# One block for the projections of the delta rule's gate and of the attention, with the finish of the delta rule beside it

## The diff under test

The stages of the delta rule and of the attention become one. The delta rule's part ends with its scan. The attention's part begins with one block that projects five chunks, two of the gate and then three of q, k and v, with two raw weight buffers and six PSUM banks. The finish of the delta rule runs in the same block (`finish_beside`): squares and root on ScalarE between its first and second weight copy; gate times gain on GpSimd behind the subtract of the third chunk; the transposes of one tile ahead of each of the jobs 16 to 20 (counted from 0) on TensorE, into the two PSUM banks that are left; the copies into `yT[1]` on ScalarE behind the copies of the same jobs. `O` is now allocated outside the stage, and the attention writes its transposed rows `yT[2]` into the same memory.

```diff
-                for b, build in enumerate((stage_mlstm, stage_deltanet, stage_attention)):
-                    yT[b] = sb(mix, f"yT{b}", [P, 4, TOK])
-                    with stage():
-                        build(l)
+                yT[0] = sb(mix, "yT0", [P, 4, TOK])
+                with stage():
+                    stage_mlstm(l)
+                yT[1] = sb(mix, "yT1", [P, 4, TOK])
+                g_O = sb(mix, "g_O", [P, NT, 512])
+                yT[2] = g_O[:, :, :].rearrange("p t e -> p (t e)").rearrange("p (h s) -> p h s", h=4)
+                with stage():
+                    stage_deltanet(l, g_O)
+                    stage_attention(l, g_O)
...
                             G.tensor_tensor(Wl[:, :, :], W[:, :, :], Wh[:, :, :], ALU.subtract).then_inc(lo, 1)
+                            if "gpsimd_after" in beside:
+                                beside["gpsimd_after"](pool, n, evA)
...
                         if not begun:
                             weights_hi(0)
+                        if "scalar_first" in beside:
+                            beside["scalar_first"](act)
...
+        def finish_beside(l, scope, O, gate, evacuated):
...
+            TR_AT, EV_AT = 16, 16
+
+            def sync(sp):
+                sp.dma_start(g[:, :], A["g_norm_g"][l, None, :].to_broadcast([P, DH])).then_inc(s_in, 16)
+
+            def scalar_first(act):
+                for t in range(NT):
+                    S.activation(sq[:, 4 * t:4 * t + 4, :], Oh[:, 4 * t:4 * t + 4, :], ACT.Square).then_inc(s_sq, 1)
+                act.wait_ge(s_ms, 1)
+                S.activation(ms[:, :], ms[:, :], ACT.Sqrt).then_inc(s_rt, 1)
+
+            def scalar(act, i):
+                if EV_AT <= i < EV_AT + NT:
+                    t = i - EV_AT
+                    act.wait_ge(s_tr, t + 1)
+                    S.activation(yT[1][:, :, t * P:(t + 1) * P], v4(pb[6 + t % 2][:, :]), ACT.Copy).then_inc(s_ev, 1)
...
+            def gpsimd_after(pool, n, evA):
+                if n == 2:
+                    pool.wait_ge(s_in, 16)
+                    for t in range(NT):
+                        pool.wait_ge(evA, evacuated(t))
+                        G.tensor_tensor(v4(gate[:, t, :]), v4(gate[:, t, :]), g[:, None, :].to_broadcast([P, 4, DH]), ALU.mult).then_inc(s_gg, 1)
+
+            def tensor_at(pe, i):
+                if TR_AT <= i < TR_AT + NT:
+                    t = i - TR_AT
+                    pe.wait_ge(s_y, t + 1)
+                    if t >= 2:
+                        pe.wait_ge(s_ev, t - 1)
+                    for h in range(4):
+                        last = tr(pb[6 + t % 2][:, h * P:(h + 1) * P], O[:, t, h * P:(h + 1) * P], ident)
+                    last.then_inc(s_tr, 1)
...
-                    project("aproj", [(A["w_in"], O_AQ + CW * n) for n in range(3)],
-                            [(n, "rows", t, None, [(a[:, t, CW * n:CW * n + CW], 0, CW)], 1.0) for n in range(3) for t in range(NT)])(
-                                l, *weight_buffers(wst, "a"))
+                    gz = sb(wst, "g_z", [P, NT, 512])
+                    beside = finish_beside(l, wst, g_O, gz, lambda t: NT + t + 1)
+                    project("zaproj", [(A["w_in"], O_GZ + CW * n) for n in range(2)] + [(A["w_in"], O_AQ + CW * n) for n in range(3)],
+                            [(n, "rows", t, None, [(gz[:, t, CW * n:CW * n + CW], 0, CW)], ACT.Silu) for n in range(2) for t in range(NT)] +
+                            [(2 + n, "rows", t, None, [(a[:, t, CW * n:CW * n + CW], 0, CW)], 1.0) for n in range(3) for t in range(NT)], beside, 6)(
+                                l, *weight_buffers(wst, "a", 2))
...
-                with ExitStack() as fst:
-                    gz = sb(fst, "g_z", [P, NT, 512])
-                    with ExitStack() as wst:
-                        project("gz", [(A["w_in"], O_GZ + CW * n) for n in range(2)],
-                                [(n, "rows", t, None, [(gz[:, t, CW * n:CW * n + CW], 0, CW)], ACT.Silu) for n in range(2) for t in range(NT)])(
-                                    l, *weight_buffers(wst, "gz"))
-                    finish_mixer(1, l, O, gz, A["g_norm_g"], DH)
```

More of the change, by code:

```diff
@@ L939, in _, with vector @@
                             last.then_inc(s_tr, 1)
+        def finish_beside(l, scope, O, gate, evacuated):
+            s_in, s_gg, s_sq, s_ms, s_rt, s_y, s_tr, s_ev = [sem(f"fin_{n}") for n in (
+                "gain_in", "gate_gained", "squared", "mean_square", "root", "gated", "transposed", "evac")]
+            sq = sb(scope, "fin_sq1", [P, NT * 4, DH])
+            g = sb(scope, "fin_g1", [P, DH])
+            ms = sb(scope, "fin_ms1", [P, NT * 4])
+            Oh = O[:, :, :].rearrange("p t (h e) -> p (t h) e", h=4)
+            TR_AT, EV_AT = 16, 16
[11 more added lines that the diff above has]
+                    S.activation(yT[1][:, :, t * P:(t + 1) * P], v4(pb[6 + t % 2][:, :]), ACT.Copy).then_inc(s_ev, 1)
+            def vector(dve, evA):
+                link = chain("dve", dve)
+                for t in range(NT):
+                    dve.wait_ge(s_sq, t + 1)
+                    last = V.tensor_reduce(ms[:, 4 * t:4 * t + 4], sq[:, 4 * t:4 * t + 4, :], AX.X, ALU.add)
+                link(last)
+                V.tensor_scalar(ms[:, :], ms[:, :], 1.0 / DH, EPS, ALU.mult, ALU.add).then_inc(s_ms, 1)
+                dve.wait_ge(s_rt, 1)
+                link(V.reciprocal(ms[:, :], ms[:, :]))
+                for t in range(NT):
+                    dve.wait_ge(s_gg, t + 1)
+                    for h in range(4):
+                        hs = slice(h * DH, (h + 1) * DH)
+                        last = V.scalar_tensor_tensor(out=O[:, t, hs], in0=O[:, t, hs], scalar=ms[:, 4 * t + h:4 * t + h + 1], in1=gate[:, t, hs],
+                                                      op0=ALU.mult, op1=ALU.mult)
+                    last.then_inc(s_y, 1)
+            def gpsimd_after(pool, n, evA):
+                if n == 2:
+                    pool.wait_ge(s_in, 16)
+                    for t in range(NT):
+                        pool.wait_ge(evA, evacuated(t))
[6 more added lines that the diff above has]
+                        pe.wait_ge(s_ev, t - 1)
+                    for h in range(4):
+                        last = tr(pb[6 + t % 2][:, h * P:(h + 1) * P], O[:, t, h * P:(h + 1) * P], ident)
+                    last.then_inc(s_tr, 1)
+            return dict(sync=sync, scalar_first=scalar_first, scalar=scalar, vector=vector, gpsimd_after=gpsimd_after, tensor_at=tensor_at)
@@ L942, in program, with stage_attention @@
         QW, KVW = AH * ADH, AKV * ADH
         NQK = AH + AKV
-        def stage_attention(l):
+        def stage_attention(l, g_O):
             (a_small, a_ctx, a_sq, a_ms, a_rt, a_nrm, a_rp, a_kv, a_dup, a_trq, a_evq, a_trk, a_evk, a_sc, a_msk, a_nm, a_df, a_ex, a_es, a_pt,
@@ L1184, in program, with stage_deltanet @@
         TCONV = TOK + 2
-        def stage_deltanet(l):
+        def stage_deltanet(l, O):
             (g_cw, g_cwt, g_cwe, g_pad, g_eps, g_cv, g_si, g_sq, g_ss, g_sr, g_ri, g_rb, g_nr, g_ktr, g_kte, g_vte,
@@ L1196, in stage_deltanet @@
             with ExitStack() as st:
-                O = sb(st, "g_O", [P, NT, 512])
                 tokens = st.enter_context(ExitStack())
```

## The computation

```python
o = _rms(o_f + _flip(o_b), norm_g) * jax.nn.silu(gz.reshape(B, T, G_HEADS, G_DH))   # finish of the delta rule
q = _rms(aq.reshape(B, T, A_HEADS, A_DH), qn_g)                                     # start of the attention
k = _rms(ak.reshape(B, T, A_KV, A_DH), kn_g)
merged = g_m * (y_m @ p['w_br_m']) + g_g * (y_g @ p['w_br_g']) + g_a * (y_a @ p['w_br_a'])
```

## Baseline

| | us |
|---|---|
| median of three runs (6373.34 to 6383.69) | 6374.29 |
| the profiled execution, its own time | 6365.49 |
| its span in the profile | 6363.8 |
| TensorE matmul busy | 5171.6 (81%) |
| VectorE busy | 3347.7 (53%) |
| ScalarE busy | 1393.7 (22%) |
| GpSimd busy | 3245.6 (51%) |

### Its profile

The page is one execution under the profiler, slowest core; times in us unless marked ns, Lnnn a source line. Parts: engine busy times, 40 slices in busy tenths (PEclk is TensorE's granted clock), DMA queues, the critical chain, the costliest instruction groups (busy, mean ns, idle before and its releaser), DMA issues. The chain is left out here.

```text
span 6363.8 us, 68841 instructions
## 1 busy us (share of the span) xinstructions
PE 5171.6 (81%) x24692; PEld 3523.5 (55%) x24692; DVE 3347.7 (53%) x7413; ACT 1393.7 (22%) x3128; POOL 3245.6 (51%) x3114
## 2 busy tenths in 40 slices
PE   6878867995888888888769788779958888888887
PEld 5767766993444444443257677669934444444432
DVE  3354525127666666666333545251276666666663
ACT  2131223112222222122122311231112222222221
POOL 2122320225777777777621223202257777777775
PEclk8888988998999999999978888879989999999999
DMA  4310011219999999999933100112199999999998
GB/s 141 119 42 7 1 34 40 70 50 323 408 403 407 404 401 405 392 406 397 356 131 113 42 8 1 34 48 70 53 341 407 403 407 406 395 405 398 404 395 348
DMA packets 507247, 1530.52 MB, mean 241 GB/s; under 512 B 57347, under 2 KB 155603, under 8 KB 504597
## 3 DMA queue, kind: packets, MB, share of 16 engines
q0 software_dynamic: 369536, 1342.48, 53.7%
q1 hardware_dynamic: 134708, 181.44, 8.5%
q10 hardware_dynamic: 2656, 2.11, 0.1%
HBM read 1520.75 MB, written 5.09 MB: 240 GB/s over the span
## 5 line engine op out<-in xcount | busy, mean ns | idle before, releaser
L2039 PE MATMUL pb<-vb,x_diags 128*128 128x512 f32 x5120 | 2496.4, 611 | 624.0 <-DMA vb<-in_p_v,x_idx 609.5
L1836 DVE CUSTOM_DVE_ANT_0 ub<-ub,h 128x1024 f32<-128x1024 f32 x1280 | 1567.2, 1225 | 1064.7 <-DMA ub<-in_p_u,x_idx 1053.9
L2039 PEld LDWEIGHTS pb<-vb,x_diags 128*128 128x128 f32 x5120 | 873.3, 189 | 1524.0 <-issue 1298.8
L1775 POOL DMA_INDIRECT ub<-in_p_u,x_idx x1280 | 1293.1, 1010 | 485.1 <-issue 362.3
L1775 POOL DMA_INDIRECT vb<-in_p_v,x_idx x1280 | 1282.7, 1002 | 409.4 <-issue 250.2
L2005 PEld LDWEIGHTS pb<-h2T,Wq 128*128 128x128 f32 x2560 | 458.8, 192 | 503.4 <-issue 500.7
L1959 ACT ACTIVATE x_diags<-identity,x_coefs 128x128 f32<-128x128 f32 x1280 | 415.5, 392 | 547.9 <-PE pb L2039 493.6
L2005 PE MATMUL pb<-h2T,Wq 128*128 128x128 f32 x2560 | 470.3, 275 | 2.3 <-DMA Wq<-in_p_wq 1.5
L237 PE MATMUL pb<-e_Whi,hS_hi 128*128 128x256 f32 x1280 | 381.3, 298 | 27.6 <-DVE e_Wlo L1657 27.6
L238 PE MATMUL pb<-e_Wlo,hS_hi 128*128 128x256 f32 x1280 | 359.5, 281 | 0.0
L239 PE MATMUL pb<-e_Whi,hS_lo 128*128 128x256 f32 x1280 | 359.0, 280 | 0.0
(11 more groups left out here) (397 smaller groups left out, 7901.8 us busy)
## 6 DMA issues: line engine op xcount, KB each, us to landing
adaW<-in_ada_w SPq DMA_DIRECT2D x40, 1024.0 KB, 10.7
e_Wg<-in_w_in SPq DMA_DIRECT2D x24, 1024.0 KB, 7.4
ub<-in_p_u,x_idx POOLq DMA_INDIRECT x1280, 6.6
vb<-in_p_v,x_idx POOLq DMA_INDIRECT x1280, 6.6
m_W<-in_w_in SPq DMA_DIRECT2D x16, 1024.0 KB, 5.7
Wq<-in_p_wq SPq DMA_DIRECT2D x8, 2048.0 KB, 19.7
g_W<-in_w_in SPq DMA_DIRECT2D x12, 1024.0 KB, 5.4
yT<-in_ada_w SPq DMA_DIRECT2D x8, 1024.0 KB, 5.5
```

Source lines behind the costliest of these rows:

```text
L1775: G.indirect_dma_start(ring[:, n % RING, :], None, table, bass.IndirectOffsetOnAxis(ap=idx[:, i % LIVE, s:s + 1], axis=0)).then_inc(in_[n ...
L1836: V.tensor_tensor_reduce(out=ub[:, n % RING, :], in0=ub[:, n % RING, :], in1=h2[:, t, :], scale=1.0, scalar=0.0, op0=ALU.mult, op1=ALU.add ...
L2039: last = mm(pb[2 * (t % 2) + j][:, :], diag[:, n % DRING, :], vb[:, n % RING, 512 * j:512 * j + 512], start=(h == 0 and s == 0), stop=(h = ...
```

## On the chip

The edit saved 0.66% of the run time.

| | before, us | after, us |
|---|---|---|
| median of five runs each | 6374.65 (6373.34 to 6383.69) | 6333.42 (6328.61 to 6347.91) |
| the profiled execution | 6365.49 | 6329.91 |
| its span | 6363.8 | 6328.2 |

The ratio is 0.9934, with an interval of 0.9915 to 0.9953: the change makes the kernel 41 us faster, where 57 were forecast. The median is 16 us above the forecast of 6317 and inside its range. In a later comparison, on chip 0, the same pair gave medians of 6334.43 (four runs) and 6390.66 (seven), 56 us apart, with a ratio of 0.9905 (0.9876 to 0.9935). What the change itself did, and what else differed, has to be told apart first.

The account below looks back on a forecast made before the run. The prediction took TensorE where fed, and elsewhere a serial line of small steps, as the bound. Removing 36.5 and 36.2 us, less 7.8 a layer, won 57.1 us: 6317 us on the 6374.3 median, range 6298 to 6343.

Parts of the forecast that it names:

- the two gaps: Between delta rule and attention's projection, before and after the gate's products: TensorE mostly idle in a serial line; would close.
- 36.35: Between last gate row and attention's first row: 36.5 us less in layer 1, 36.2 in layer 2.
- Gain vector ahead of the weights: SP's queue, before the first weight load: costs 0.5 us a layer, bounds 0.35 to 2.9.
- Transposes: TensorE, between the block's products: twenty transposes, 0.44 us for each four, 2.2 us a layer.
- Semaphores and table load: Attention's stage end and ScalarE's root: 63 more clears cost 4.9 us, one more table load 0.2, per layer.
- the delta rule's stage end: Between delta rule and attention's next weight load: 6.3 us removed in layer 1, with 72 semaphores cleared there.
- No drain at the table load: ScalarE, before attention's root: the sum left out the skill's drain, which would add 2.8 us in two layers.
- Rival 1, the late finish: TensorE waits at the transposes, blocked updates costing up to 4.63 us each; 13.2 us a layer, 6343 us; chance 0.07.
- the 3 us of the forecast: VectorE's updates of a tile end some 3 us after the last gate product.
- the 14 us to spare: Between a tile's updates on VectorE and the first transposes, six jobs or 17 us after the last gate product.
- Rival 2, the low clock: TensorE's clock stays low through the block, 2.2 us more a job; 6423 us if all 24 ran so; chance 0.03.
- Rival 3, no gain: The gaps between delta rule and attention's projection could be filled already, so nothing is won; chance 0.01.

Follow-up runs that it names:

- the fourth experiment: Against the changed kernel, the stage's end between delta rule and attention came back, with the new block kept; 6358.03 us in one run.
- the fifth experiment: Against the changed kernel, the transposes of the delta rule's rows stood ahead of jobs 6 to 10 in place of 16 to 20; 6378.37 us in one run.

## Looking back

### Why the prediction was right, and where it was off

*Direction and cause.* What was forecast to go went: the two gaps are closed, TensorE runs from 858.4 to the last row at 934.6 at a granted clock of 1.00 behind a first job at 0.50, and rows of gate and attention follow each other 2.85 us apart. The forecast for the block itself was 36.35 - 0.5 - 2.2 = 33.65 us a layer; measured are 31.2.

*Gain vector ahead of the weights: the term that was mis-sized.* The prediction put it at 0.5 us, "one short transfer ahead of a long one, and nothing makes the queue wait for the landing". It costs 2.3 us, nearer the upper bound of 2.9, a whole landing, than the issue. Two layers make 3.6 of the 4.9 us by which the block falls short. Putting the load behind the weights gave 2.1 and 3.3 us back. The other 1.3 us lie in the first job and in the spacing of the products, and aren't told apart.

*Transposes.* 0.44 us for four, as forecast, with the granted clock at 1.00 before and behind them. TensorE's rows around the first of them in the changed kernel:

```profile
906.45 0.28 PE L244 MATMUL pb<-a_Whi,hS_lo 128*128 128x256 f32 x1
906.56 0.60 PE L1008 MATMUL pb<-identity,g_O 128*128 128x128 f32 x4
906.92 0.36 PE L242 MATMUL pb<-a_Whi,hS_hi 128*128 128x256 f32 x1
```

*Semaphores and table load.* Forecast were 4.9 + 0.2 = 5.1 us a layer for attention with its end; measured are 5.0, 10.0 in two layers. The estimate of 0.078 us for one clear was a little high: for 63 more of them the gap grew by 4.7 us in layer 1 and 4.3 in layer 2, 0.069 to 0.075 each. With 97 single clears replaced by ranges, it fell by 8.14 - 1.63 = 6.5 us (layer 2: 5.9), which is 0.06 to 0.07 each if the ranges cost nothing. That both stages' merging gives next to nothing by itself was not seen: the sum held 6.3 us for the delta rule's stage end that went (72 clears) and 4.9 for the clears that came. With 56 clears at that end, the fourth experiment finds the two equal within 0.4 us.

*No drain at the table load.* In the rows of ScalarE above, the last square ends at 939.24, the table load starts at 939.26 and attention's root at 940.55, 1.29 us behind the load's start. From the last square to the root it is 1.31 us, where it was 1.11: the 0.2 us of the sum. The Trainium skill, ScalarE: Activation LUTs, "What ACT_TABLE_LOAD costs", puts a drain of some 1.38 us on top; as in the earlier trace rows, this trace shows none between the load and the next activation.

*Rival 1, the late finish.* It didn't come. Updates of g_O and the transposes in the changed kernel, by tile g_O, and GpSimd's last gate row and next subtract:

```profile
L990 DVE SCALAR_TENSOR_TENSOR g_O<-g_O,fin_ms,g_z x20: 338/341/4775, 883.7 to 897.1; 128x128 f32<-128x128 f32 x20
...
L1008 PE MATMUL pb<-identity,g_O x20: 272/273/273, 906.6 to 920.0; 128*128 128x128 f32 x20
```

```profile
890.13 1.46 POOL L999 TENSOR_TENSOR g_z<-g_z,fin_g 128x512 f32<-128x512 f32 x1 [1.42 <-ACT g_z L627]
891.94 4.61 POOL L586 TENSOR_TENSOR a_Wlo<-a_W,a_Whi 128x2048 fp32r<-128x2048 f32 x1 [0.35 <-ACT a_Whi L614]
```

One update took 4.775 us, and the subtract that runs then takes 4.61: the price that the prediction set for one blocked update. The Trainium skill, SBUF — State Buffer, "Who interferes with whom", says that a VectorE instruction with two SBUF inputs contends with a GpSimd instruction that reads SBUF, and that their shared ports are an exclusive lock; the trace agrees, since this one update took as long as the subtract beside it. With it the last update ended some 8 us behind the last gate row, not the 3 us of the forecast, so of the 14 us to spare some 9 were left ahead of the first transposes. The last tile's own came 22 us after its update.

*Rival 2, the low clock.* It didn't come either: 1.00 through 71 us, the short transposes included. Where it did fall, in the fifth experiment, TensorE had stood for 3.0 to 6.5 us ahead of each low stretch, and one wait of 3.0 us was not followed by one. Rival 3, no gain, falls with the 52.4 us of the touched parts.

*The time.* The touched parts gave 52.4 us of the 57.1 forecast. The first comparison showed 41, the second 56. Of the 16 us by which the first comparison's median lies above the forecast, the touched parts explain 5. In that comparison's one pair of profiles the untouched stages, which the forecast held equal, took 17.9 us more; for the medians themselves no stages are on record. Between profiles of one kernel these stages differ by 26 to 29 us. So the mechanism was right, and how near the time came to 6317 was in part luck. The prediction allowed 9 us for that, the distance of one profiled execution from the median, and only on the lower side; the runs show three times as much.

### What to carry to other kernels

A serial line of load, split and finish between two matrix stages can be closed by running the finish under the next products, if it is put far enough behind: measure the distance in jobs, since a wait of 3 us on TensorE cost here its length and, most times, products at the low clock behind it. A small load ahead of a large one on the same queue should be priced nearer its landing than its issue, and put behind the loads that something waits for. Where a gain is under 1%, compare stage by stage over several profiles; one pair of them mixed 18 us from stages that the edit doesn't touch into a change of 53.

### What the runs showed of the hardware

- At the end of a stage with 97 semaphores, cleared one by one, all engines stand for 7.5 to 8.1 us; clearing runs of neighbouring numbers takes the same gap to 1.6 us.
- Moving the weight buffers by 32 bytes changed the spacing of the same 128x256 products to 0.1133 us at a granted clock of 1.00, where the versions without the move show 0.117 to 0.120, with changes inside one block. The kernel before holds 0.1178 in all profiles. What in the address does it wasn't tried.
- A wait of TensorE for 3.0 us was followed by a granted clock of 0.50 to 0.64 in three of four cases in one stretch, and by 1.00 in the fourth.
- A weight load whose issue stands 0.58 us behind that of a short load reached ScalarE's first copy 2.3 us later, counted from the block's first issue, than with the short load behind it or elsewhere.
